# Token means of three RMS norms: squares as the stationary operand and a diagonal product, in place of a product with a matrix of ones

**Trace summary.** One profiled execution on the slowest core, in us unless ns is written; L12 is line 12 of the kernel. 1 busy time (PEld: TensorE's weight loads), 2 busy tenths in 40 slices (PEclk: granted clock), 3 DMA queues, 4 the chain that ended last, 5 costly groups with the idle time before them and its releaser, 6 DMA issues. The chain is left out here.

```text
span 1986.2 us, 34276 instructions
## 1 busy us (share of the span) xinstructions
PE 1722.0 (87%) x15514; PEld 1038.3 (52%) x15514; DVE 625.5 (31%) x1389; ACT 406.9 (20%) x823; POOL 89.4 (5%) x77
## 2 busy tenths in 40 slices
PE   4775557999898987899997499999999999999973
PEld 2354434546464644899996234444444444444442
DVE  4477772013131124455564501111111111111124
ACT  2343222021213123444443210000000000000001
POOL 2600000000000000000000100000000000000000
PEclk8887778999899998899999699999999999999996
DMA  9032244102002030021230689999999999999913
GB/s 388 24 105 80 90 138 157 45 0 96 11 25 82 0 127 21 35 75 75 86 127 33 229 312 378 405 404 399 401 401 402 401 407 400 404 403 416 403 45 113
DMA packets 52950, 404.39 MB, mean 204 GB/s; under 512 B 10548, under 2 KB 17204, under 8 KB 23748
## 3 DMA queue, kind: packets, MB, share of 16 engines
q1 hardware_dynamic: 47652, 384.35, 48.9%
q0 software_dynamic: 5152, 17.84, 3.3%
HBM read 383.47 MB, written 16.56 MB: 201 GB/s over the span
## 5 line engine op out<-in xcount | busy, mean ns | idle before, releaser
L1588 PE MATMUL bank<-place,x 128*32 128x384 f32 x3120 | 258.2, 489 | 0.9 <-ACT x L1651 0.9
L1588 PE MATMUL bank<-ring_tail,x 128*32 128x384 f32 x3024 | 249.8, 488 | 1.4 <-issue 1.4
L1323 PE MATMUL bank<-a_h,w_h 128*128 128x320 f32 x576 | 181.8, 316 | 20.1 <-DVE w_l L1404 11.3
L1323 PE MATMUL bank<-a_l,w_h 128*128 128x320 f32 x576 | 179.0, 311 | 0.0
L1323 PE MATMUL bank<-a_h,w_l 128*128 128x320 f32 x576 | 178.9, 311 | 0.0
L1588 PEld LDWEIGHTS bank<-place,x 128*32 128x32 f32 x3120 | 100.5, 110 | 147.4 <-issue 143.9
L1588 PEld LDWEIGHTS bank<-ring_tail,x 128*32 128x32 f32 x3024 | 98.2, 110 | 145.1 <-issue 143.8
L1682 DVE TENSOR_SCALAR hT<-bank,gvr 32x256 f32<-32x256 f32 (+1 forms) x192 | 92.2, 480 | 249.2 <-PE bank L1618 246.7
L1693 DVE TENSOR_TENSOR hid<-sq,bank 128x384 f32<-128x384 f32 x48 | 23.7, 549 | 440.0 <-issue 362.6
L1001 PE MATMUL bank<-place,hT 128*128 128x512 f32 x320 | 138.0, 592 | 0.0
L1618 PE MATMUL bank<-ring_tail,hidT 128*32 128x256 f32 x2304 | 130.0, 384 | 6.1 <-issue 6.1
(11 more groups left out here) (346 smaller groups left out, 1884.6 us busy)
## 6 DMA issues: line engine op xcount, KB each, us to landing
place<-w_e_dram SPq DMA_DIRECT2D x97, 1536.0 KB, 11.3
ring_tail<-w_e_dram SPq DMA_DIRECT2D x95, 1536.0 KB, 11.4
place<-w_ada_dram SPq DMA_DIRECT2D x12, 2048.0 KB, 8.0
place<-w_qk_dram SPq DMA_DIRECT2D x4, 2048.0 KB, 10.3
place<-w_vo_dram SPq DMA_DIRECT2D x4, 2048.0 KB, 11.9
place<-w_gate_dram SPq DMA_DIRECT2D x4, 2048.0 KB, 8.0
place<-w_pAB_dram SPq DMA_DIRECT2D x4, 1536.0 KB, 6.5
place<-w_out_dram SPq DMA_DIRECT2D x2, 2048.0 KB, 7.6
```

The source lines that it names most:

```text
L1323: mm = pe.matmul(PS[bank][:, 0:TH], wp[:, n % RING, j * P:(j + 1) * P], ap[:, n % RING, x * TH:(x + 1) * TH], start=(k == 0 and i == 0), s ...
L1588: mm = pe.matmul(PS[bank + j][TJ * g:TJ * g + TJ, 0:FC], x[:, e % 2, 2 * c + k, TJ * j:TJ * j + TJ], w[:, k, FC * g:FC * g + FC], start=(c ...
```

**Old kernel.**

| What | Value |
|---|---|
| time, median of 3 (lowest to highest) | 1986.22 us (1984.21 to 1990.53) |
| time of the profiled execution | 1987.99 us |
| span of the profile | 1986.2 us |
| TensorE matmul busy | 1722.0 us (87%) |
| TensorE weight load busy | 1038.3 us (52%) |
| VectorE busy | 625.5 us (31%) |
| ScalarE busy | 406.9 us (20%) |
| mean granted clock of TensorE | 0.929 |

**Computes.**

```python
def layer_stream(x, mod, C0, n0, m0, s0, p):
    shift1, scale1, gate1, shift2, scale2, gate2 = (mod[:, i] for i in range(N_MOD))
    h = modulate(rmsnorm(x, p['norm_mix']), shift1, scale1)
    out, C, n, m, s = mixer(h, C0, n0, m0, s0, p)
    x = x + gate1[:, None] * out
    h = modulate(rmsnorm(x, p['norm_ffn']), shift2, scale2)
    x = x + gate2[:, None] * ec_moe(h, p['w_router'], p['b_router'], p['w_e1'], p['w_e3'], p['w_e2'])
    return x, C, n, m, s
...
y_prompt = rmsnorm(xp, norm_final)
y_sample = rmsnorm(xs, norm_final)
```

**Modification.** For each slab of squares, five 128x128 blocks of it (128 tokens each) become the stationary operand, and two columns of the matrix of 1/1024 the moving one, so that the sums stand with the token on the partition, in five columns. Epsilon, reciprocal and root act on those five columns. VectorE then multiplies the identity by each column (and by 1024) into a diagonal of 128x640, and TensorE multiplies that with the matrix of 1/1024, which spreads each token's factor over all partitions of PSUM. The normalising products read the factor from PSUM, in two pieces per slab (512 and 128 tokens), where one piece was read from SBUF. The buffers called tmp go away; the diagonal takes the place of rsb.

```diff
         def pe_mean_square(pe, n):
             for k in range(KD):
                 pe.wait_ge(sem("squares"), 8 * n + k + 1)
-                pe.matmul(PS[MS[n][0]][:, 0:LAT], meanw[:], sq[:, k % 2, 0:LAT], start=(k == 0), stop=(k == 7))
-                pe.matmul(PS[MS[n][1]][:, 0:CTX], meanw[:], sq[:, k % 2, LAT:TOK], start=(k == 0),
-                          stop=(k == 7)).then_inc(sem("squares_summed"), 1)
+                for t in range(NT):
+                    mm = pe.matmul(PS[MS[n][1]][:, 256 + 2 * t:258 + 2 * t], sq[:, k % 2, t * P:(t + 1) * P],
+                                   meanw[:, 0:2], start=(k == 0 and t == 0), stop=(k == 7), skip_group_check=True)
+                mm.then_inc(sem("squares_summed"), 1)
+            pe.wait_ge(sem("diagonal"), n + 1)
+            pe.matmul(PS[MS[n][0]][:, :], meanw[:], diag[:, 0:LAT], start=True, stop=True)
+            pe.matmul(PS[MS[n][1]][:, 0:CTX], meanw[:], diag[:, LAT:TOK], start=True, stop=True
+                      ).then_inc(sem("rms_spread"), 1)
...
-        def dve_inverse_mean(dve, v, n, tmp):
+        def dve_inverse_mean(dve, v, n):
             dve.wait_ge(sem("squares_summed"), 8 * n + 8)
-            v(dve.tensor_scalar(tmp[:, 0:LAT], PS[MS[n][0]][:, 0:LAT], EPS, None, ALU.add))
-            v(dve.tensor_scalar(tmp[:, LAT:TOK], PS[MS[n][1]][:, 0:CTX], EPS, None, ALU.add))
-            dve.reciprocal(tmp[:], tmp[:]).then_inc(sem("inverse_mean"), 1)
-
-        def act_rms(act, n, tmp):
+            v(dve.tensor_scalar(rcol[:, 0, :], PS[MS[n][1]][:, 256:256 + 2 * NT:2], EPS, None, ALU.add))
+            dve.reciprocal(rcol[:, 0, :], rcol[:, 0, :]).then_inc(sem("inverse_mean"), 1)
+            dve.wait_ge(sem("rms"), n + 1)
+            dve.scalar_tensor_tensor(diag[:].rearrange("p (t x) -> p t x", t=NT),
+                                     bc(ident.unsqueeze(1), [P, NT, P]), float(D),
+                                     bc(rcol[:, 1, :].unsqueeze(2), [P, NT, P]), ALU.mult,
+                                     ALU.mult).then_inc(sem("diagonal"), 1)
+
+        def act_rms(act, n):
             act.wait_ge(sem("inverse_mean"), n + 1)
-            act.activation(rsb[:], tmp[:], ACT.Sqrt).then_inc(sem("rms"), 1)
+            act.activation(rcol[:, 1, :], rcol[:, 0, :], ACT.Sqrt).then_inc(sem("rms"), 1)
+
+        def rms_of(n):
+            return ((slice(0, LAT), PS[MS[n][0]][:, :]), (slice(LAT, TOK), PS[MS[n][1]][:, 0:CTX]))
 
         def dve_normalise(dve, n):
-            dve.wait_ge(sem("rms"), n + 1)
+            dve.wait_ge(sem("rms_spread"), n + 1)
             for k in range(KD):
                 if k >= 2:
                     dve.wait_ge(sem("modulated"), 8 * n + k - 1)
-                dve.tensor_tensor(sq[:, k % 2, :], xT[:, k, :], rsb[:], ALU.mult).then_inc(sem("normalised"), 1)
+                for t, r in rms_of(n):
+                    ins = dve.tensor_tensor(sq[:, k % 2, t], xT[:, k, t], r, ALU.mult)
+                ins.then_inc(sem("normalised"), 1)
...
-                dve_inverse_mean(dve, v, 2, tmp)
-                dve.wait_ge(sem("rms"), 3)
+                dve_inverse_mean(dve, v, 2)
+                dve.wait_ge(sem("rms_spread"), 3)
                 for k in range(KD):
-                    dve.scalar_tensor_tensor(yT[:, k, :], xT[:, k, :], par[:, PC_NFIN + k:PC_NFIN + k + 1], rsb[:],
-                                             ALU.mult, ALU.mult).then_inc(sem("y_done"), 1)
+                    for t, r in rms_of(2):
+                        ins = dve.scalar_tensor_tensor(yT[:, k, t], xT[:, k, t], par[:, PC_NFIN + k:PC_NFIN + k + 1],
+                                                       r, ALU.mult, ALU.mult)
+                    ins.then_inc(sem("y_done"), 1)
```

More of the change, by code:

```diff
@@ L103, in program @@
         rsb = sb("rsb", [P, TOK])
+        diag = rsb
+        rcol = sb("rcol", [P, 2, NT])
         sq = sb("sq", [P, 2, TOK])
@@ L282, in program @@
             t5 = sb("t5", [P, 12, GN], F32, st)
-            tmp = sb("tmp", [P, TOK], F32, st)
             tp = sb("tp", [P, 4, 4, GN], F32, st)
@@ L348, in _ @@
                     act_square(act, 0, k)
-                act_rms(act, 0, tmp)
+                act_rms(act, 0)
                 act_ada(act, 2, 0)
@@ L442, in _ @@
                     dve.tensor_tensor(xT[:, k, 0:LAT], xT[:, k, 0:LAT], posT[:, k], ALU.add).then_inc(sem("x_pos"), 1)
-                dve_inverse_mean(dve, v, 0, tmp)
+                dve_inverse_mean(dve, v, 0)
                 dve_ada(dve, 2, 0)
@@ L1267, in program @@
             tm = sb("tm", [P, 2, TH], F32, st)
-            tmp = sb("tmp6", [P, TOK], F32, st)
             AHEAD, RING = 2, 3
@@ L1358, in _ @@
                     act_square(act, 1, k)
-                act_rms(act, 1, tmp)
+                act_rms(act, 1)
                 act_modulate(act, 1, hT)
@@ L1408, in _ @@
                 dve_gain(dve, 1, PC_NFFN).then_inc(sem("gain_ready"), 1)
-                dve_inverse_mean(dve, v, 1, tmp)
+                dve_inverse_mean(dve, v, 1)
                 dve_normalise(dve, 1)
@@ L1703, in program @@
             yT = sb("yT", [P, KD, TOK], F32, st)
-            tmp = sb("tmp9", [P, TOK], F32, st)
             block = st.enter_context(nc.Block())
@@ L1732, in _ @@
                     act_square(act, 2, k)
-                act_rms(act, 2, tmp)
+                act_rms(act, 2)
             @block.vector
```

**Effect.** New time over old: 1.0058, so slower.

| Kernel | median, us | lowest to highest | ratio to before, 95% interval |
|---|---|---|---|
| before | 1986.73 (6 runs) | 1984.21 to 1990.53 | |
| changed | 1998.97 (6 runs) | 1995.24 to 2002.33 | 1.0058, 1.0042 to 1.0075 |

The change makes the kernel 12.2 us slower; by the interval of the ratio it is 8.3 to 14.9 us. The profiled execution of the changed kernel has a span of 1998.6 us and a mean granted clock of 0.92.

The account below looks back on a forecast made before the run. The prediction took the three norms' chains, with nothing else of weight running, to count fully in the total. Losses of about 8, 2.6 and 3.5 us were summed to 14 us slower: about 1999 us, range 1979 to 2005.

Parts of the forecast that it names:

- All hangs on the clock, and it falls: Sums of all three norms: the long stretch of two-column products lets TensorE's clock fall to half, 2.3 us a slab.
- About four slabs at half clock cost 4.5 us in each of the later norms: Sums of the second and last norm: about four slabs run at half clock, costing 4.5 us in each norm.
- The tail gives back 2.9 us, less 0.9 for a spread at half clock: Second and last norm, last sum to factor: 6.0 us becomes 3.1; the spread at half clock costs another 0.9.
- The two-piece product from PSUM: Last norm, normalising product: reading PSUM in two pieces costs about 1 us.
- 2.6 and 3.5 forecast: Net losses forecast for the second and last norm, in us, after slabs and spread at half clock.
- The first norm loses about 8 us, with its modulation products behind it at half clock: First norm: the clock stays at half; sums and the modulation products, now waiting for the spread, lose about 8 us.
- the other side: All three norms: weight loads keep the clock full, sums cost what they did, 5.5 us gained, 1981 us; faster 0.24.
- 0.7 for a clock that stays full: First norm at full clock: only 0.7 us is gained, since the modulation products wait for the spread.

**Why the prediction was right in its sum and wrong in one of its terms.**

**The main cause.** The change loses because TensorE's granted clock is 0.50 in most of its sums. A slab of squares is then worth 2.13 us, where the old sums took about 1.1 us. In the changed kernel the sums of the last norm took 14.3 us and 10.9 of them at 0.50. With all 128 columns of the constant matrix moving, and the same weight loads and the same tail, they took 9.2 us at 1.00, and the kernel was faster than before, 1977.7 against 1989.3 us. Putting two columns back in the last norm alone cost 6.3 us there. The loss is thus the price of the two-column sums' clock, and it hides a tail that is a gain.

**All hangs on the clock, and it falls.** Right. It was read from one stretch of before, in which such short products ran amid others and TensorE was busy 7.3 of 8.3 us at 0.50. The trace after shows 11.2 of 11.2 us busy at 0.50 in the first norm. In the second and last norm the clock fell some microseconds into the sums. That the number of moving columns decides it here is shown by the two runs just named, with 128 columns throughout and with two in the last norm alone; what in them keeps the clock up is not shown. The Trainium skill (TensorE: Matmul & The Clock Gate, What's actually happening) gives two levels, 1.2 and 2.4 GHz; the trace agrees in that the settled stretches here stand at 0.50 or 1.00.

**About four slabs at half clock cost 4.5 us in each of the later norms.** Right in size in the trace of the changed kernel: the sums ended 4.5 us later in the second norm (measured from the last slab of x to the first step behind the sums, 6.4 us before and 11.0 after) and 5.0 us later in the last (from the first transposing product, 16.2 and 21.2 us). But the number four came from no row, and it does not hold in every execution. With the first norm alone put back as before, the same sums of the second norm stood at 0.50 nearly from their start and ended 7.4 us later than before (13.8 us where it had been 6.4). Why the clock fell sooner in that execution stays open.

**The tail gives back 2.9 us, less 0.9 for a spread at half clock.** Right: 6.0 us became 4.1 us in the changed kernel, and 3.0 us with the clock at 1.00, where 3.1 had been worked out from rows of five-column steps and one slab's passes. The two-piece product from PSUM cost the last norm 7.42 - 6.46 = 0.96 us, against 1 forecast. In all the second norm lost about 2.9 us up to the first expert product (62.9 us became 65.8 us from the last slab of x) and the last 3.8 us (31.6 became 35.4 us), against 2.6 and 3.5 forecast.

**The first norm loses about 8 us, with its modulation products behind it at half clock.** This is the term that was mis-sized. From the first square to the first product of the next stage it was 37.6 us before and 40.8 us after: 3.2 us. In two other executions with the first norm of before, one of the unchanged kernel and one with that norm alone put back, it was 36.8 and 36.7 us, so that the loss is 3.2 to 4.1 us.

The sums lost 5.4 us. What failed is the stretch behind them: the prediction left the modulation products at half clock, as they were before, and set them behind the spread. It did not split its 8 us, but what the 5.4 leave of them would be a loss of 2.6 us there. Measured from the end of the sums to the first normalised slab it was 14.9 us before and 12.7 us after, a gain of 2.2 us. The ends of the two stretches, a modulation product between them, and the first product of the next stage, before and then after:

```profile
40.20 0.69 DVE L233 TENSOR_SCALAR tmp<-bank 128x512 f32<-128x512 f32 x1 [8.56 <-PE bank L223]
...
48.50 3.64 PE L192 MATMUL bank<-place,cs 128*32 128x512 f32 x16
...
55.06 1.55 DVE L246 TENSOR_TENSOR sq<-xT,rsb 128x640 f32<-128x640 f32 x2
...
65.05 1.87 PE L533 MATMUL bank<-hT,wg 128*16 128x512 f32 x2 [10.32 <-PEq L279]
```

```profile
45.30 0.16 DVE L240 TENSOR_SCALAR rcol<-bank 128x5 f32<-128x5 f32 x1 [13.94 <-PE bank L225]
...
57.95 1.67 DVE L261 TENSOR_TENSOR sq<-xT,bank 128x512 f32<-128x512 f32 x4
...
68.00 1.86 PE L548 MATMUL bank<-hT,wg 128*16 128x512 f32 x2 [10.38 <-PEq L295]
```

Before, TensorE sat idle for 4.7 us behind the first modulation product, while ScalarE waited for the long reciprocal, and the rest ran at 0.50 (the second product took 3.64 us). In the changed kernel ScalarE is free when the first product ends, and the clock rises during it (0.50 over 50 to 51 us, 0.81 over 51 to 52, 1.00 over 52 to 53); the second one took 1.92 us, and the two products of two columns, one behind each, 1.05 us each where the same two had taken 1.87. This goes with the tail: from the second modulation product to the first normalised slab, the clock stood at 0.50 in all three traces in which the first norm ends as before, and at 1.00 in all three in which it ends with the short reciprocal and the spread. The shorter reciprocal thus paid by way of an engine that the prediction had booked as a victim. The same step was too dark for the other side as well: with 128 columns moving the first norm gained 2.5 us, where the prediction had counted 0.7 for a clock that stays full.

**Why the total still fit.** The prediction's own terms, 8 + 2.6 + 3.5 = 14.1 us on 1986.2 us, make 2000.3 us and not the 1999 that it states. The three norms lost 3.2 + 2.9 + 3.8 = 9.9 us by these two traces, not 14; against a second trace of the unchanged kernel, whose norms took 36.8, 62.8 and 31.3 us, it is 4.0 + 3.0 + 4.1 = 11.1 us. The two profiled executions are 12.4 us apart. The other 2.5 us lie outside the norms: 1.3 us in the loads before the last norm, 1.0 in the mixer, the rest in small steps. The second trace of the unchanged kernel has a load wait of 9.6 us as well (8.6 in the first, 9.9 with the change) and a mixer 3.5 us shorter than the first, so these 2.5 us are not shown to belong to the change. The median's 12.2 us has an interval of 8.3 to 14.9 us, which holds 9.9 and 11.1. The moment at which the clock falls adds to the scatter: the second norm took 3.3 us more in the execution in which it fell sooner, and the six times of the changed kernel lie 7.1 us apart. So part of the agreement with 1999 us is luck, and the range of 1979 to 2005 us held the case of a clock that stays full (1981 us) too.

**What stays open.** With 128 columns moving, the norms gained 2.5 (first), 3.0 and 2.5 us by the trace, 8.0 in all, and the times say 11.7 us with an interval from 8.8 us. The mixer of that trace is 2.1 us shorter as well (1010.0 against 1012.1 us), and such differences stand between executions of one kernel; what part of the remaining 3.7 us is chance was not settled.

**What to carry to other kernels.**

Where a product is turned round so that few columns move and weight loads set the pace, price it at both clock levels, from a row of the same kind at either, and look at what the granted clock does in a stretch of it; a busy share of 100% says nothing of it. A wide moving operand that hides behind the weight loads can be cheaper than a narrow one: here 128 columns cost 9.2 us and two cost 14.3. When an elementwise step on a wait chain shrinks, look also at the idle time that it leaves on TensorE, and at the clock of what comes behind it.

**What the runs showed of the hardware that was not expected.**

Eighty f32 products with 128x128 weights took 14.3 us with two moving columns each and 9.2 us with 128: less work took longer, since the granted clock was 0.50 in most of the first and 1.00 in the second. In the first norm the sums of both began at 28 us at the slower pace. With 128 columns the clock was 0.95 over 34 to 36 us (in the run with two columns in the last norm alone), with two it was 0.50 up to 45.2 us. In the second norm the clock of the two-column sums fell after 3.7 us in one execution and within 1 us in another, of a program that differs from it in the first norm alone. One caution on the recorded clock: in the run with 128 columns everywhere it stands at 1.00 from 28 us on, though the products went at about 0.2 us each until 32.5 us, the pace of half clock; the pace of equal instructions is the surer sign.
